# Context projection moved into the last K/V quarter, last partial sums of q and u moved beside the attention steps, filler and weight order replanned (8-core transformer block)

## The diff under test

- The context tokens (CT) are loaded ahead of the fourth quarter's K/V weights and x rows instead of behind everything; VectorE alone modulates them, and their K and V are computed inside the fourth K/V quarter, in one PSUM bank.
- The fourth quarter's partial sums of q blocks 1 to 7 and of u (15 groups of 4 matmuls, "lq" and "lu") leave the stretch ahead of the attention and become FILL work of steps 0 to 5.
- The attention goes through the first four query blocks for K/V head 0, then for K/V head 1, then block by block; the first scores need only q block 0 and K blocks 0 to 2.
- Four of the u groups, the g groups, the output groups and the mixing are laid on other steps; step 22 has no FILL, the mixing of the second half lies beside one output group a step (steps 23 to 30), and copies of transposed probabilities are split over ScalarE and VectorE in steps 10 to 22.
- Weight order: w_ada blocks 12 to 19 are asked for earlier (they were used up to the output projection's last column block), and only blocks 10 and 11 and their gates reach the steps after 30. Context, cosine and sine tables come in a layout with long rows in DRAM.

The diff, cut to its core:

```diff
         WQ = [("ada", 4, 1), ("ada", 0, 0), ("win", 2, 2), ("ada", 5, 1), ("ada", 1, 0), ("ada", 6, 1), ("ada", 2, 0),
-              ("ada", 7, 1), ("ada", 3, 0), ("win", 1, 0), ("win", 4, 1), ("ada", 12, 2), ("ada", 13, 3), ("win", 5, 2),
-              ("win", 6, 3), ("ada", 14, 0), ("ada", 8, 0), ("wout", 0, 0), ("wout", 1, 2), ("ada", 9, 3), ("ada", 15, 1),
-              ("ada", 10, 3), ("ada", 11, 1), ("ada", 16, 3), ("wout", 2, 1), ("wout", 3, 0), ("ada", 17, 3), ("ada", 18, 2),
-              ("ada", 19, 3), ("ff1", 0, 2), ("ff1", 1, 1), ("ada", 20, 0), ("ada", 21, 0),
+              ("ada", 7, 1), ("ada", 3, 0), ("win", 1, 0), ("ada", 12, 2), ("win", 4, 1), ("ada", 14, 2), ("ada", 13, 3),
+              ("ada", 15, 2), ("win", 6, 3), ("win", 5, 2), ("ada", 16, 0), ("ada", 8, 1), ("ada", 17, 0), ("wout", 0, 1),
+              ("ada", 9, 0), ("wout", 1, 2), ("ada", 18, 3), ("ada", 19, 0), ("wout", 2, 3), ("ada", 10, 0), ("ada", 11, 0),
+              ("wout", 3, 0), ("ff1", 1, 1), ("ff1", 0, 2), ("ada", 20, 0), ("ada", 21, 0),
               ("ff1", 2, 2), ("ada", 22, 0), ("ff1", 3, 1), ("ada", 23, 0)]
...
-        PAIRS = [(hk, t, p) for t in range(NT) for hk in range(2) for p in range(2)]
+        PAIRS = [(hk, t, p) for hk in range(2) for t in range(4) for p in range(2)]
+        PAIRS += [(hk, t, p) for t in range(4, NT) for hk in range(2) for p in range(2)]
         NP = len(PAIRS)
         MAINS = [PSB[4], PSB[6], PSB[7]]
-        FILL = {k: [("q", t)] for k, t in ((0, 0), (1, 1), (2, 2), (3, 3), (6, 4), (7, 5), (8, 6), (9, 7))}
-        FILL.update({4: [("u", 4, 0)], 5: [("u", 5, 0)], 10: [("u", 6, 0)], 11: [("u", 7, 0)]})
-        FILL.update({12 + t: [("g", 2 * t), ("g", 2 * t + 1)] for t in range(NT)})
-        FILL.update({20: [("u", 4, 1), ("u", 5, 1)], 21: [("u", 6, 1), ("u", 7, 1)]})
-        FILL.update({22 + i: [("out", i // 4, (1, 2, 3, 0)[i % 4])] for i in range(8)})
-        FILL.update({30: [("out", 0, 4)], 31: [("out", 1, 4)], 32: [("out", 0, 5)], 33: [("out", 0, 6)], 34: [("out", 1, 5)]})
+
+
+        def halves(f):
+            return [(f, 0)], [(f, 1)]
+
+        def whole(*fs):
+            return [(f, h) for f in fs for h in ((None,) if f[0] in ("lq", "lu") else (0, 1))]
+
+        FILL = {0: (whole(("lq", 1), ("lq", 2)), whole(("lq", 3))), 1: (whole(("lq", 4), ("lq", 5)), whole(("lq", 6), ("lq", 7)))}
+        FILL.update({2 + m: (whole(("lu", m, 0), ("lu", m, 1)), whole(("q", m))) for m in range(4)})
+        FILL.update({6 + i: halves(("q", 4 + i)) for i in range(4)})
+        FILL.update({10 + 2 * tg + i: (whole(("u", 4 + 2 * i, tg)), whole(("u", 5 + 2 * i, tg))) for tg in range(2) for i in range(2)})
+        FILL.update({14 + t: (whole(("g", 2 * t)), whole(("g", 2 * t + 1))) for t in range(NT)})
+        FILL[22] = ([], [])
+        FILL.update({23 + i: halves(("out", i // 4, (1, 2, 3, 0)[i % 4])) for i in range(8)})
+        FILL.update({31 + i: halves(f) for i, f in enumerate([("out", 0, 4), ("out", 1, 4), ("out", 0, 5), ("out", 0, 6)])})
         NSTEP = 35
-        FILLS = [f for k in range(NSTEP) for f in FILL[k]]
+        FILLS = [f for k in range(NSTEP) for f, h in FILL[k][0] + FILL[k][1] if h != 1]
+        ENDED = [len([0 for j in range(k + 1) for f, h in FILL[j][0] + FILL[j][1] if h != 1]) for k in range(NSTEP)]
         MAIN = {f: MAINS[i % 3] for i, f in enumerate(FILLS)}
-        GELU = {6: FILL[4] + FILL[5], 12: FILL[10] + FILL[11], 21: FILL[20], 22: FILL[21]}
-        GELU.update({13 + t: FILL[12 + t] for t in range(NT)})
-        Q_ROPE = {4: 2, 5: 3, 10: 4, 12: 5, 13: 6, 14: 7}
-        K_ROPE = {4: 4, 5: 5, 10: 6, 11: 7, 12: 8, 13: 9}
-        Q_FLIP = {0: (0, 1), 1: (1, 0), 2: (1, 1), 3: (1, 2), 4: (1, 3), 5: (0, 2), 6: (0, 3), 7: (1, 4), 8: (1, 5), 9: (1, 6),
-                  10: (1, 7), 11: (0, 4), 13: (0, 5), 14: (0, 6), 15: (0, 7)}
-        K_FLIP = {k + 1: t for k, t in K_ROPE.items()}
-        QR_I = {ct: i for i, ct in enumerate([(0, 0), (0, 1), (1, 0), (1, 1), (1, 2), (1, 3), (0, 2), (0, 3), (1, 4), (1, 5), (1, 6),
-                                              (1, 7), (0, 4), (0, 5), (0, 6), (0, 7)])}
-        QR_T = sorted(QR_I, key=QR_I.get)
-        SIDE = {4: ("ada", 12), 6: ("ada", 13), 13: ("ada", 14), 16: ("ada", 8), 17: ("gate", 8), 28: ("ada", 15),
-                30: ("ada", 10), 31: ("gate", 10)}
-        SIDE.update({18 + i: ("mix", 0, 2 * i + 1) for i in range(4)})
-        SIDE.update({22: ("mix", 1, 1), 23: ("mix", 1, 3), 24: ("mix", 1, 5), 25: ("mix", 1, 6), 26: ("mix", 1, 7)})
-        BESIDE = {16: ("bb", 0), 17: ("bb", 1), 22: ("mix", 1, 0), 23: ("mix", 1, 2), 24: ("mix", 1, 4), 25: ("ada", 9), 26: ("gate", 9)}
-        BESIDE.update({18 + i: ("mix", 0, 2 * i) for i in range(4)})
+        GELU = {4: [("ua", 0), ("ua", 1)], 6: [("ua", 2), ("ua", 3)]}
+        GELU.update({11 + i: [f for f, h in FILL[10 + i][0] + FILL[10 + i][1] if h == 1] for i in range(12)})
+        Q_ROPE = {0: 1, 1: 2, 4: 3, 10: 4, 11: 5, 12: 6, 13: 7}
+        K_ROPE = {1: 3, 3: 4, 5: 5, 10: 6, 11: 7, 12: 8, 13: 9}
+        Q_FLIP = {1: (0, 1), 2: (0, 2), 3: (1, 0), 4: (1, 1), 5: (0, 3), 6: (1, 2), 7: (1, 3), 8: (1, 4), 9: (1, 5), 10: (1, 6),
+                  11: (1, 7), 12: (0, 4), 13: (0, 5), 14: (0, 6), 15: (0, 7)}
+        K_FLIP = {1: 3, 3: 4, 5: 5, 11: 6, 12: 7, 13: 8, 14: 9}
+        QR_T = [(0, 0), (0, 1), (0, 2), (1, 0), (1, 1), (0, 3), (1, 2), (1, 3), (1, 4), (1, 5), (1, 6), (1, 7), (0, 4), (0, 5), (0, 6), (0, 7)]
+        QR_I = {ct: i for i, ct in enumerate(QR_T)}
+        SIDE = {3: ("ada", 12), 6: ("ada", 14), 8: ("ada", 13), 10: ("ada", 15), 15: ("ada", 16), 16: ("ada", 8), 18: ("ada", 17),
+                23: ("ada", 9), 24: ("gate", 9), 26: ("ada", 18), 29: ("ada", 19), 31: ("ada", 10)}
+        SIDE.update({19 + i: ("mix", 0, 2 * i + 1) for i in range(4)})
+        BESIDE = {16: ("bb", 0), 17: ("bb", 1), 18: ("gate", 8)}
+        BESIDE.update({19 + i: ("mix", 0, 2 * i) for i in range(4)})
+        BESIDE.update({23 + h: ("mix", 1, h) for h in range(8)})
...
         def pt_on_v(u):
 
-            return 12 <= (u + 2) // 2 <= 21
+            return u % 2 == 1 and 10 <= (u + 1) // 2 <= 22
...
-            e.wait_ge(*t_u.at(7, 1))
+            e.wait_ge(*t_g.at(9))
             load_x(2)
+            e.wait_ge(*t_g.at(13))
             load_x(3)
+            e.wait_ge(*s_z.at(6))
+            load_x(0)
             e.wait_ge(*s_z.at(7))
-            load_x(0)
             load_x(4)
...
             for s in range(4):
                 load_w("ada", 4 + s)
                 load_w("ada", s)
+                if s == 3:
+                    e.wait_ge(*t_ada.at(7))
+                    e.dma_start(out=CT, in_=ctxT.rearrange("p (k t) -> p k t", k=16)).then_inc(*d_ctx.up(0))
                 e.dma_start(out=wt("win", 2)[:, 4 * s:4 * s + 4, :], in_=part(2, s)).then_inc(*d_kv[s].up(0))
                 for k in range(4 * s, 4 * s + 4):
                     load_xT(k)
                 if s == 3:
-                    e.dma_start(out=ROPEC, in_=ropeC.rearrange("(t p) d -> p t d", p=128)).then_inc(*d_rop.up(0))
-                    e.dma_start(out=ROPES, in_=ropeS.rearrange("(t p) d -> p t d", p=128)).then_inc(*d_rop.up(1))
+                    e.dma_start(out=ROPEC, in_=ropeC.rearrange("p (t d) -> p t d", d=128)).then_inc(*d_rop.up(0))
+                    e.dma_start(out=ROPES, in_=ropeS.rearrange("p (t d) -> p t d", d=128)).then_inc(*d_rop.up(1))
                 if s > 0:
                     e.wait_ge(*t_os.at(s - 1, "q", 7))
                 e.dma_start(out=WSQ, in_=part(0, s)).then_inc(*d_qs[s].up(0))
+                if s == 0:
+                    e.dma_start(out=IDB, in_=ident).then_inc(*d_id.up(0))
+                if s == 3:
+                    e.dma_start(out=NEG, in_=masks.rearrange("p (a b c) -> p a b c", a=3, b=2)).then_inc(*d_neg.up(0))
+                    load_w("win", 1)
                 if s > 0:
                     e.wait_ge(*t_os.at(s - 1, "u", 3, 1))
                 e.dma_start(out=WSU, in_=part(3, s)).then_inc(*d_us[s].up(0))
-                if s == 0:
-                    e.dma_start(out=IDB, in_=ident).then_inc(*d_id.up(0))
-            e.wait_ge(*t_ada.at(7))
-            e.dma_start(out=CT, in_=ctxT.rearrange("(k p) t -> p k t", p=128)).then_inc(*d_ctx.up(0))
-            e.dma_start(out=NEG, in_=masks.rearrange("p (a b c) -> p a b c", a=3, b=2)).then_inc(*d_neg.up(0))
-            first = [(kind, i) for kind, i, s in WQ].index(("win", 1))
+            first = [(kind, i) for kind, i, s in WQ].index(("ada", 12))
             for kind, i, s in WQ[first:]:
                 if (kind, i) == ("win", 4):
-                    e.wait_ge(*s_hct.at(9))
                     e.wait_ge(*v_hct.at(15))
+                if (kind, i) == ("ada", 12):
+                    e.wait_ge(*t_os.at(3, "kv", 9))
...
+            kv_w = wt("win", 2)
+
+            def quarter(s, g, pb):
+
+                for kk in range(4):
+                    k = 4 * s + kk
```

(210 more changed lines are left out.)

150 lines of the change are left out of this document (62 added, 88 removed).

## What the kernel has to compute

```python
h_ctx = modulate(ctx, mod_c[:, 0], mod_c[:, 1])        # mod = silu(cond) @ w_ada + b_ada, six chunks of 2048
k_ctx, v_ctx = context_kv(h_ctx, w_in)                 # 256 context tokens, columns K and V of w_in
h = modulate(x, mod[:, 0], mod[:, 1])
q, k, v, u, g = split_projection(h @ w_in)             # 1024 + 256 + 256 + 1024 + 1024 columns
q, k = axial_rope(q, rope), axial_rope(k, rope)
attn = windowed_attention(q, k, v, k_ctx, v_ctx, sink) # 8 heads, 2 K/V heads, 128-query blocks, 384 + 256 keys
gm = gelu(u) * (w_s @ layer_norm(gelu(g)) + b_s)       # per chunk of 128 positions, 8 heads
x = layer_norm(ALPHA * x + mod[:, 2] * (concat(attn, gm) @ w_out), ln1_g, ln1_b)
ff = square(relu(modulate(x, mod[:, 3], mod[:, 4]) @ w_ff1)) @ w_ff2
x = layer_norm(ALPHA * x + mod[:, 5] * ff, ln2_g, ln2_b)
```

## The kernel as it stood

| | before |
|---|---|
| time, median of 3 | 1489.98 us (1488.89 to 1490.26) |
| profiled execution, its own time | 1492.87 us |
| its span on the slowest core (core 3) | 1491.3 us |
| TensorE (PE) busy | 1350.4 us, 91% |
| VectorE (DVE) busy | 654.9 us, 44% |
| ScalarE (ACT) busy | 355.9 us, 24% |
| DMA, mean over the span | 121 GB/s |
| chain of waits: PE, DMA, DVE, issue, ACT | 73%, 17%, 5%, 3%, 2% |

### Profiler output for the unedited kernel

One profiled execution on the slowest core, in us unless ns is written; L12 is line 12 of the kernel. 1 busy time (PEld: TensorE's weight loads), 2 busy tenths in 40 slices (PEclk: granted clock), 3 DMA queues, 4 the chain that ended last, 5 costly groups with the idle time before them and its releaser, 6 DMA issues.

```text
span 1491.3 us, 21568 instructions; the slowest of 8 cores (1485.8 to 1491.3 us)
## 1 busy us (share of the span) xinstructions
PE 1350.4 (91%) x8038; PEld 650.2 (44%) x8038; DVE 654.9 (44%) x1071; ACT 355.9 (24%) x660; POOL 56.4 (4%) x103
## 2 busy tenths in 40 slices
PE   0777488999889899999999999999999999999996
PEld 0333255554445345444444444444444444444442
DVE  0244265766675555842443222433222333212677
ACT  0200056776645017321000111000111000111332
POOL 1111000000000000000000000000000000000000
PEclk9987799999999999999999999999999999999998
DMA  9999998553966999599424324325335235239322
GB/s 160 189 206 205 240 155 135 114 121 66 179 166 133 199 170 202 118 161 171 93 57 90 80 57 97 73 57 105 65 63 107 57 64 106 57 71 162 107 85 85
DMA packets 23845, 180.03 MB, mean 121 GB/s; under 512 B 3200, under 2 KB 7552, under 8 KB 13504
## 3 DMA queue, kind: packets, MB, share of 16 engines
q0 software_dynamic: 16624, 155.42, 56.1%
q1 hardware_dynamic: 7120, 23.23, 4.3%
HBM read 311.26 MB, written 8.39 MB: 214 GB/s over the span
## 4 chain that ended last, share of the span: by engine, by line
PE 73%; DMA 17%; DVE 5%; issue 3%; ACT 2%; POOL 0%; DVEq 0%; ACTq 0%; SPq 0%; POOLq 0%
PE ps L573 43%; PE sc L573 22%; DMA regB<-xT 8%; DMA regA<-ropeS 3%; DMA regW<-w_ada 3%; DMA regW<-w_ff 2%; PE ps L579 2%; PE ps L619 2%; DVE regD L1332 1%; DVE regA L1179 1%; ACT regD L936 1%; PE ps L733 1%; DVE regD L1171 1%; PE sc L714 1%; DVE regC L1171 0%
## 5 line engine op out<-in xcount | busy, mean ns | idle before, releaser
L573 PE MATMUL ps<-regC,regW 128*128 128x512 bf16 x1344 | 294.8, 379 | 1.5 <-DMA regW<-w_ff 1.5
L573 PEld LDWEIGHTS ps<-regC,regW 128*128 128x128 bf16 x1344 | 131.4, 98 | 161.5 <-issue 4.7
L573 PE MATMUL sc<-regC,regW 128*128 128x512 bf16 x768 | 169.4, 379 | 0.6 <-ACT regC L936 0.6
L936 ACT ACTIVATE regD<-sc 128x512 f32<-128x512 f32 x48 | 28.7, 597 | 463.1 <-PE sc L573 463.1
L573 PE MATMUL ps<-regW,regB 128*128 128x512 bf16 x576 | 136.1, 379 | 1.8 <-DMA regW<-w_ff 1.8
L936 ACT ACTIVATE regD<-ps 128x512 f32<-128x512 f32 (+1 forms) x126 | 80.0, 635 | 235.4 <-PE ps L573 223.5
L573 PE MATMUL ps<-regW 128*128 128x512 bf16 x576 | 136.1, 379 | 0.0
L1171 DVE TENSOR_TENSOR regD<-ps,regD 128x512 f32<-128x512 f32 (+2 forms) x106 | 69.4, 656 | 140.8 <-PE ps L573 135.0
L1171 DVE TENSOR_TENSOR regW<-regD 128x512 bf16<-128x512 f32 x64 | 44.3, 692 | 179.6 <-ACT regD L936 179.6
L573 PEld LDWEIGHTS sc<-regC,regW 128*128 128x128 bf16 x768 | 74.7, 98 | 92.1 <-issue 2.4
L573 PE MATMUL ps<-regW,regC 128*128 128x512 bf16 x384 | 94.3, 398 | 7.7 <-DMA regW<-w_out 4.0
(11 more groups left out here) (159 smaller groups left out, 1372.6 us busy)
## 6 DMA issues: line engine op xcount, KB each, us to landing
regW<-w_ff POOLq DMA_DIRECT2D x31, 2048.0 KB, 13.1
regW<-w_ada POOLq DMA_DIRECT2D x24, 2048.0 KB, 22.9
regW<-w_in POOLq DMA_DIRECT2D x4, 2048.0 KB, 17.2
regA<-x_tm SPq DMA_DIRECT2D x8, 1024.0 KB, 10.8
regW<-w_out POOLq DMA_DIRECT2D x4, 2048.0 KB, 17.0
regB<-xT POOLq DMA_DIRECT2D x12, 640.0 KB, 39.4
y<-regA SPq DMA_DIRECT2D x7, 1024.0 KB, 3.9
regC<-w_in POOLq DMA_DIRECT2D x8, 512.0 KB, 32.1
```

Of the source, the lines that this page charges most:

```text
L573: ins = te.matmul(out, lhsT=lhs, rhs=rhs, start=(first and i == 0), stop=(last and i == len(pairs) - 1))
L936: return s.activation(out=out, in_=src, func=func, **kw)
```

## Timing with the edit

Run time went up by 1.1%.

| | before | after |
|---|---|---|
| time, median | 1490.12 us | 1507.57 us |
| ratio to before, 95% interval | | 1.0113 (1.0089 to 1.0136) |
| span of the slowest core | 1491.3 us (core 3) | 1506.6 us (core 1) |
| PE busy | 1350.4 us | 1352.4 us |
| DVE busy | 654.9 us, 1071 instructions | 662.5 us, 1087 instructions |

A forecast was written before the change was run, and what follows sets the result against it. It took TensorE to be held by DMA up to the attention, later by small VectorE waits and transfers again. Head 1, middle 5 and transfers 6 us sum to 12 us, so 1478 us, range 1465 to 1492.

The forecast's parts named there:

- the head: Stretch up to the first attention scores: scores start near 199 us, 14 us earlier, but worth only about 1 us net.
- the last sums take back most of this: Head: 15 quarter groups, 13.5 us of PE work, move behind the first scores, leaving about 1 us of gain.
- the sum: Whole kernel: 1 + 5 + 6 = 12 us faster, so 1478 us, all other matmuls unchanged.
- counter-case: Slower, about 1499 us, if 8.9 us of context transfer run unhidden and early attention steps give nothing back; chance 0.14.
- The middle: From 350 to 450 us: a third of 14.5 us PE idle back, 5 us, by split probability copies and single fills.
- The transfers: From 500 to 560 us: w_ada blocks 12 to 19 leave the full stretch; 6 of 11 us back.

## Review

### Why the prediction was wrong

The forecast was 1478 us, 12 us faster: 1 us from the head, 5 us from fewer waits at 350 to 450 us, 6 us from transfers moved out of a full stretch. The kernel became 17 us slower (ratio 1.0113).

The main cause of the measured outcome is a doubled piece of work on VectorE. In attention steps 2 to 5 the changed kernel rotates each q group twice, since a group that lies whole in a step has two entries in the FILL table and the loop that starts the rotation passes over both. The trace counts 24 multiplications of this kind from 200 to 300 us instead of 16, with their additions 8.0 us of VectorE. With the rotation made once, and nothing else altered, the kernel took 1.0042 (1.003 to 1.0055) of the time before instead of 1.0113 (each measured against the kernel before on its own chip): about 10.6 of 17 us. In the traces the MLP's first matmul then starts 10.8 us earlier. A second pair of kernels that differ in this alone, both with the last sums ahead of the attention, agrees in sign: from 1.0178, or 1.012 by the lower two of that kernel's four executions, to 1.0070.

Point by point:

- **The head came at the forecast time, by another path.** The first scores were put at about 199 us, 14 us earlier: the cosine and sine tables at 185 us, with 8.9 us of context transfer ahead of them less 2 us for longer rows in DRAM, and 14 us of rotations and transposes behind them. They came at 200.33 us on the slowest core, 12.4 us earlier. But the sine table landed at 180.5 us and nothing waited for it. The chain went through the context: 15.03 us for its transfer, 5.27 us for its modulation on VectorE, and 6.12 + 3.49 us for its K and V on TensorE, of which the last two had no term. That the total fits is luck. What the longer rows gave, no run shows.
- **That the last sums take back most of this beside the attention was about right.** They carry 13.5 us of TensorE work, so 1 us was left of the head. With single rotations, putting the sums back ahead of the attention moved the first scores from 199.7 to 212.8 us and cost 4 us in the end (1.0070 against 1.0042, with intervals that meet at their ends).
- **The step that failed: the sum had no term for what happens to the first attention steps between 200 and 300 us.** It took TensorE's matmuls as unchanged, which they are (8038 in both), and did not count VectorE's instructions from the new table. TensorE's idle time there grew from 8.4 to 24.1 us on the slowest cores, and the steps from 2 to 6 took 47.1 us instead of 28.3 us, for 8 more quarter groups, 6.9 us of TensorE. With single rotations they took 36.5 us, 1.3 us more than before when these 6.9 us are taken off. The forecast's own counter-case, 1499 us, named these steps, with more rotations and sums on VectorE, but only as a chance (14% for any slowdown) and as work that is moved. It was in part work that is doubled, and it could be read from the diff.
- **TensorE pays for the extra 2 us because of what stands behind them on VectorE.** In step 4 of the changed kernel the second rotation ends at 242.27 us, then come the sums, the copy of the transposed attention output at 243.39 us and the score maxima at 243.59 us. TensorE, done with the scores at 241.5 us, idles 2.44 us for the copy, and the maxima, which the exponentials and so the next step's scores wait for, start 2.1 us behind the scores. With one rotation the wait is 0.26 us and the maxima start 0.1 us behind the scores. The Trainium skill, "PSUM — Partial Sum Buffer", section "Engine vs sequencer instructions", says that VectorE's queue is strictly first in, first out and that matmuls start in program order; the trace agrees: the filler matmuls stand behind the blocked transposes until 244.14 us, though VectorE had finished reading their bank at 241.48 us.
- **The clock added to it, and the forecast had no term for this either.** From 200 to 300 us the granted clock was 0.90 to 0.95 of 2.4 GHz on the eight cores, against 1.00 on seven of them and 0.97 on the eighth before. In steps 2 to 6 (core 1 in each) it was 1.00 before, 0.86 in the changed kernel and 0.92 with single rotations; two groups of 16 matmuls took 5.30 us in the changed kernel, where 3.62 us is usual. Of the 9.2 us that single rotations gave back in these steps, 3.3 us are the same 306 matmuls run faster and 5.9 us are idle time.
- **The middle came in part at most.** From 350 to 400 us the idle time fell from 7.9 to 1.3 us, and from 400 to 450 us it rose from 6.6 to 9.6 us; together 14.5 us became 10.9 us, where 5 us less were forecast. But the changed kernel does its steps some 22 us later, so these stretches hold other work. Compared by steps, no gain shows in the later part: from step 20 to step 31 it took 3.7 us longer with one filler group (3.45 us) less, and TensorE was idle for 14.5 us instead of 10.3 us (core 1 in both). It waited 8.8 us there for the mixing's sums on VectorE, against 7.2 us before.
- **The transfers came, and more.** The idle time from 500 to 560 us fell from 7.5 to 2.4 us and the granted clock rose from 0.94 to 0.97, about the 6 us that were forecast. From step 31 to the MLP the kernel made up 10.9 us, 14.4 us with the one output group more that it had to do there; about 3 us of this are three w_ada blocks, net, that it had done earlier beside the attention. But the new order of the weights costs waits elsewhere: block 12, used a step earlier, was waited for 2.8 us on the slowest core (3.8 us with single rotations), and block 10, which now stands behind blocks 16 to 19, 4.9 us on the slowest core and 3.1 us on core 3.

Two other explanations were tried and do not carry the loss. Putting VectorE's copy and maxima ahead of the K rotation and the sums, with doubled rotations, left the time from the first scores to step 6 as it was (64.4 against 64.5 us; ratio 1.0086, with an interval that overlaps the changed kernel's), and with single rotations it cost 8 us more: the K transposes then waited for their rotation instead. The copy alone put first gave 3.8 us up to step 6 and only 1.5 us up to the MLP (ratio 1.0072). And taking the sums out of the steps gave nothing back (1.0178, or 1.012 by the lower two executions).

What stays open is the rest, 6.3 us (0.42%), that is left with single rotations. The trace (core 1) shows waits that the kernel before does not have: for the last sums in steps 0 to 2 (3.6 and 2.8 us), and for the two w_ada blocks (3.8 and 3.1 us); the wait for the copy from 200 to 300 us is 5.3 us, where it was 0.4 us. The granted clock in steps 2 to 6 is still 0.92 instead of 1.00. Against this stands what came back behind step 31. None of them was taken away by itself, so how the 6.3 us divide among them is not shown.

### What to carry to other kernels

When a change rewrites a table that several engines read, go through each engine's loop over it and count its instructions; a loop that passes twice over an entry does not show in the output. Compare the counts by shape of the traces first (here x24 against x16), ahead of any theory on the order of the work. And in a pipelined step ask which instruction of an engine TensorE waits for next, and put no more work in front of it than fits beside TensorE's own; moving that instruction forward only helps if nothing that was in front of it is needed as soon. Compare two kernels from step to step and not by fixed stretches of time: once one is 22 us behind, the same stretch holds other work.

### What the runs showed of the hardware that was not expected

An engine that is busy for 71% of a stretch (VectorE, 35.73 of 50 us from 200 to 250 us) held TensorE at 72% in the same stretch, because of where its instructions stood and not because it was full: with single rotations both were busier in that stretch (core 1, VectorE 37.91 us, TensorE 39.34 us). 8.0 us of extra work on VectorE moved the end by 10.6 us, more than the work itself; the matmuls beside it slowed down too: in steps 2 to 6 the same 306 matmuls took 37.68 us at a granted clock of 0.86 and 34.41 us at 0.92.
